# Second mixer of a two-layer decoder: memory heads one projection chunk earlier, other PSUM banks, and the sample work's forget sums and mask in other attention blocks

**Trace summary.** The page is one execution under the profiler, slowest core; times in us unless marked ns, Lnnn a source line. Parts: engine busy times, 40 slices in busy tenths (PEclk is TensorE's granted clock), DMA queues, the critical chain, the costliest instruction groups (busy, mean ns, idle before and its releaser), DMA issues.

```text
span 2110.4 us, 43919 instructions; the slowest of 8 cores (2084.7 to 2110.4 us)
## 1 busy us (share of the span) xinstructions
PE 1849.6 (88%) x15368; PEld 992.9 (47%) x15368; DVE 988.5 (47%) x2078; ACT 857.9 (41%) x1601; POOL 485.5 (23%) x532
## 2 busy tenths in 40 slices
PE   4567888899889999998978788888799999998998
PEld 2233434455445455454544445545444454544655
DVE  3444554644344455356644343423444543555544
ACT  2255442411324324423546667677543234222211
POOL 1121123011013223224431112223133232220110
PEclk8698998899989999998988898989999999999999
DMA  9733335897848767659772224465577877665992
GB/s 205 135 62 74 51 41 85 116 120 91 121 61 118 112 105 110 94 81 177 159 132 41 40 43 62 62 92 83 81 106 110 117 104 107 95 84 81 195 148 74
DMA packets 188172, 209.83 MB, mean 99 GB/s; under 512 B 13132, under 2 KB 125900, under 8 KB 187963
## 3 DMA queue, kind: packets, MB, share of 16 engines
q0 software_dynamic: 173152, 175.29, 59.5%
q1 hardware_dynamic: 14811, 31.74, 4.3%
HBM read 360.69 MB, written 20.51 MB: 181 GB/s over the span
## 4 chain that ended last, share of the span: by engine, by line
PE 73%; DVE 9%; ACT 7%; issue 6%; DMA 3%; ACTq 0%; DVEq 0%; POOL 0%; another core or an unknown queue 0%; SPq 0%; POOLq 0%
PE bank L779 30%; PE bank L795 14%; PE bank L694 3%; PE bank L1091 2%; PE bank L535 2%; DVE xn L1611 2%; PE bank L938 2%; PE bank L664 2%; PE bank L1024 2%; PE bank L757 2%; PE bank L1042 2%; DVE hT L1690 2%; ACT rstd L1191 2%; PE bank L1065 2%; PE bank L496 1%
## 5 line engine op out<-in xcount | busy, mean ns | idle before, releaser
L779 PE MATMUL bank<-xn,wgu 128*128 128x512 bf16 (+1 forms) x3520 | 670.6, 350 | 7.4 <-DVE xn L1611 4.1
L779 PEld LDWEIGHTS bank<-xn,wgu 128*128 128x128 bf16 x3520 | 312.6, 98 | 332.5 <-issue 21.4
L1690 DVE TENSOR_TENSOR hT<-bank,hT 128x512 f32<-128x512 f32 (+1 forms) x560 | 322.3, 606 | 131.4 <-PE bank L1091 64.4
L1822 DVE TENSOR_TENSOR aT<-bank,sg 128x512 bf16<-128x512 f32 (+1 forms) x220 | 133.8, 611 | 472.4 <-PE bank L779 261.8
L795 PE MATMUL bank<-aT,wdn 128*128 128x512 bf16 (+1 forms) x1760 | 339.2, 351 | 14.1 <-DVE hT L1690 12.0
L2310 POOL DMA_INDIRECT Vr<-cv,idx x128 | 124.8, 975 | 580.9 <-PE bank L694 281.9
L795 PEld LDWEIGHTS bank<-aT,wdn 128*128 128x128 bf16 x1760 | 156.3, 98 | 178.0 <-issue 25.3
L1311 ACT ACTIVATE sg<-bank 128x512 f32<-128x512 f32 (+1 forms) x220 | 116.3, 533 | 272.1 <-PE bank L779 267.4
L1547 ACT ACTIVATE PT<-bank,biasJ 128x512 bf16<-128x512 f32 (+3 forms) x320 | 179.1, 623 | 83.0 <-PE bank L1042 40.8
L2245 POOL DMA_DIRECT2D wgu<-w_gu x88 | 78.7, 901 | 362.6 <-PE bank L779 339.2
L1284 ACT ACT_TABLE_LOAD x55 | 70.6, 1283 | 172.2 <-DVE tmpS L1765 146.3
(11 more groups left out here) (281 smaller groups left out, 2193.8 us busy)
## 6 DMA issues: line engine op xcount, KB each, us to landing
wgu<-w_gu POOLq DMA_DIRECT2D x88, 512.0 KB, 11.5
wdn<-w_down POOLq DMA_DIRECT2D x20, 1024.0 KB
stg<-xp SPq DMA_DIRECT2D x16, 512.0 KB
y_p<-stg SPq DMA_DIRECT2D x16, 512.0 KB
wmkv<-w_mkv POOLq DMA_DIRECT2D x4, 1024.0 KB, 41.3
mks<-cmk POOLq DMA_DIRECT2D x16, 256.0 KB, 4.9
mvs<-cmv POOLq DMA_DIRECT2D x16, 256.0 KB, 4.4
Kr<-cmk POOLq DMA_DIRECT2D x16, 256.0 KB
```

Of the source, the lines that this page charges most:

```text
L779: mm = e.matmul(bk[:, 0:n], lhsT=WGU[l][s][:, kk, half, jj * 128:(jj + 1) * 128], rhs=xn[i][:, kk, :], start=kk == 0, stop=kk == 7)
L1690: e.tensor_tensor(out=hT[i][:, c, :], in0=B.t(key)[:, 0:n], in1=hT[i][:, c, :], op=ALU.add).then_inc(*B.drain(key))
L1822: e.tensor_tensor(out=aT[AT[p][i]][:, 2 * jb + jj, :], in0=B.t(key)[:, 0:n], in1=sg[SGS[(l, j, i)]][:, 0:n], op=ALU.mult).then_inc(*B.drai ...
```

**Timings so far.**

| What | Value |
|---|---|
| median of three runs | 2,107.93 us |
| the profiled execution's own time | 2,111.96 us |
| its span, slowest core | 2,110.4 us |
| spans of all cores | 2,084.7 to 2,110.4 us |
| TensorE busy | 1,849.6 us, 88% of the span |
| VectorE, ScalarE busy | 988.5 us, 857.9 us |
| chain that ended last | PE 73%, DVE 9%, ACT 7%, issue 6% |

**Task.**

```python
def decoder(x, q_pos, pool_prev, mem_k, mem_v, past, ...):
    for l in range(DEPTH):                                   # 2 layers
        z = rmsnorm(h, g_mix[l]) @ w_in[l]
        z_tok, z_mem = z[..., :TOK_WIDTH], z[..., TOK_WIDTH:]   # 512 | 512
        if l < N_A:
            tok, st = pool_mix(pool_prev[l], z_tok, w_pool[l], pool_scale[l])
        else:                                                # second mixer
            q = rmsnorm(z_tok.reshape(B, S, FOX_HEADS, FOX_HEAD_DIM), g_fox_q[l - N_A])
            tok = fox_attention(q, k_all, v_all, f_q, f_all, q_pos, k_pos).reshape(B, S, TOK_WIDTH)
        qm = rmsnorm(z_mem.reshape(B, S, MEM_HEADS, MEM_HEAD_DIM), g_mem_q[l])
        mo = mem_attention(qm, mem_k[l], mem_v[l]).reshape(B, S, MEM_WIDTH)
        h = h + jnp.concatenate([tok, mo], axis=-1) @ w_out[l]
        h = h + swiglu(rmsnorm(h, g_ffn[l]), w_gu[l], w_down[l])
        if l == N_A - 1:
            k_new, v_new, logf_new = shared_kv(h, g_kv, w_kv, g_fox_k, w_fg, b_fg)
            ...
            f_all = jnp.cumsum(logf_all, axis=1)
            f_q = f_all[:, -S:]

def fox_attention(...):      # per block of 128 queries
    s = q k^T * scale + (f_q[t] - f_k[s]);  masked causally;  softmax(s) @ v

def mem_attention(q, mk, mv):
    s = jnp.einsum('bqhd,bmhd->bhqm', q, mk).astype(jnp.float32) * (q.shape[-1] ** -0.5)
    p = jax.nn.softmax(s, axis=-1)
    return jnp.einsum('bhqm,bmhd->bqhd', p.astype(mv.dtype), mv)
```

**Patch.** Within a tile's projection, memory scores and exponentials move from chunks 3 to 6 to chunks 2 to 5, and memory values, denominators and outputs from chunks 4 to 7 to chunks 3 to 6. Projection chunks use banks 0, 3, 1, 2, 5, 1, 2, 5 in place of 0, 1, 2, 3, 0, 1, 0, 1. The memory values' bank is 0 in place of 2. Attention score pairs use banks (0, 3) and (1, 2) in place of (1, 3) and (2, 0). On VectorE, the mask of the samples' new keys moves from block k % 4 == 3 to k % 4 == 1, and the sums of the forget values from the end of k % 4 == 3 to the following k % 4 == 2.

```diff
--- before.py
+++ after.py
@@ -164,9 +164,9 @@
 EXTRA = (2, 3)
 MOVED = (4,)
 SHORT = (5,)
-SCORE = ((1, 3), (2, 0))
+SCORE = ((0, 3), (1, 2))
 CHUNKS = (4, 5, 6, 7, 0, 1, 2, 3)
-IPB = {4: 0, 5: 1, 6: 2, 7: 3, 0: 0, 1: 1, 2: 0, 3: 1}
+IPB = {4: 0, 5: 3, 6: 1, 7: 2, 0: 5, 1: 1, 2: 2, 3: 5}
 NSUM = {0: 9, 1: 22, 2: 30}
 OPG = {(1, o): o for o in range(8)}
 OPG.update({(2, o): g for o, g in enumerate((0, 1, 2, 4, 5, 8, 10, 11))})
@@ -581,7 +581,7 @@
                 n = TILES[i][1]
                 P2 = PM[l]
                 kn, kd = ("mn", l, i, h), ("md", l, i, h)
-                bn, bd = B.take((2,) if l else (6,), kn), B.take(SIDE if l else (7,), kd)
+                bn, bd = B.take((0,) if l else (6,), kn), B.take(SIDE if l else (7,), kd)
                 w.wait_ge(*B.empty(kn))
                 for mc in range(2):
                     w.wait_ge(*B.drained(("ms", l, i, h, mc)))
@@ -1101,10 +1101,10 @@
                     head_norm_sum(1, J, CHUNKS[g - 1])
                 if g == 1 and J:
                     turn(J - 1, 3)
-                if g >= 4:
-                    mem_values(1, J, g - 4)
                 if 3 <= g < 7:
-                    mem_scores(1, J, g - 3)
+                    mem_values(1, J, g - 3)
+                if 2 <= g < 6:
+                    mem_scores(1, J, g - 2)
             scores(J, 0)
             head_norm_sum(1, J, CHUNKS[7])
             nb = len(BLOCKS[J])
@@ -1552,10 +1552,10 @@
                 if g:
                     head_rstd(1, J, CHUNKS[g - 1])
                 head_square(1, J, c)
-                if g >= 4:
-                    den(1, J, g - 4)
                 if 3 <= g < 7:
-                    exps(1, J, g - 3)
+                    den(1, J, g - 3)
+                if 2 <= g < 6:
+                    exps(1, J, g - 2)
             block(J, 0)
             head_rstd(1, J, CHUNKS[7])
             nb = len(BLOCKS[J])
@@ -1798,10 +1798,8 @@
         def narrow_slot():
             s = count["slot"]
             count["slot"] += 1
-            step_mask(s - 2)
             step_scores(s - 1)
             step_output(s - 2)
-            step_forgets(s)
 
         def ffn(p, hook):
             l, tiles = PASSES[p]
@@ -2167,15 +2165,18 @@
                     head_norm(1, J, CHUNKS[g - 1])
                 if g == 1 and J:
                     turn(J - 1, 3)
-                if g >= 4:
-                    mem_output(1, J, g - 4)
+                if 3 <= g < 7:
+                    mem_output(1, J, g - 3)
             head_norm(1, J, CHUNKS[7])
             nb = len(BLOCKS[J])
             for k in range(nb):
                 if k % 4 == 0:
                     step_keys(count["slot"])
                 if k % 4 == 1:
+                    step_mask(count["slot"] - 2)
                     step_bias(count["slot"])
+                if k % 4 == 2 and (J or k > 2):
+                    step_forgets(count["slot"] - 1)
                 if (J, k, 1) in OPS:
                     out_proj(1, J - 1, [OPS[(J, k, 1)]])
                 if turned(J, k) is not None:
```

**Predicted.** The prediction took ScalarE as the next limit in the second mixer's projections, under a 21.2 us ceiling. It summed 8 us, 4 us and about 1 us to 13 us less, so 2,095 us, range 2,088 to 2,104 us.

**Effect.** The kernel now needs 0.84% less time.

The changed kernel takes 2,091.34 us (median), against 2,107.93 us before. The ratio is 0.9916, 95% interval 0.9897 to 0.9936, so 17.7 us less (2,107.93 x 0.0084), between 13.5 and 21.7 us. The ratio of each experiment is to the kernel before as it was timed alongside that experiment, so it is not the quotient of two medians printed in this document.

The account below looks back on a forecast made before the run.

Parts of the forecast that it names:

- the waits before chunks: Second mixer's projections: TensorE stood 9.9 us because a chunk's bank was two chunks old and undrained; expected to lose their cause.
- The ceiling and the next limit: Second mixer's projections: 21.2 us of TensorE waits at most, not expected in full because ScalarE limits next.
- Shorter full chunks: Projections: ScalarE's period per full chunk falls from 4.64 to 3.98 us; three chunks in four tiles give 8 us.
- TensorE's 6.9 us of waits before the second score pair: Projections: the pair's bank still held the last memory head; with other banks this wait was to lose its cause.
- moving the heads forward: Projections: memory heads one chunk earlier fill early gaps and relieve the last chunk, about 1 us a tile, 4 us.
- The forget sums and the mask: Attention blocks, VectorE: moved from ahead of the normalisation TensorE waited 7.2 us for, they save 1 us or so.
- The term put at nothing: Second mixer's attention blocks: said to keep TensorE busy; apart from the moved sums and mask, no saving was priced there.

**Why the prediction was right, and which term it missed.**

**The time.** Forecast 2,095 us, 13 us less, range 2,088 to 2,104; measured 2,091.34 us, a ratio of 0.9916 (0.9897 to 0.9936), 17.7 us less. Direction and range held; the size was 4.7 us short by the ratio, 3.7 us by the median. Mean of eight cores in one trace each, the four projections lost 13.0 us, the attention blocks 7.0 us and the end of the stage 1.4 us, where the prediction had 12, nothing and 1 us.

**The main cause is how far apart two uses of a PSUM bank stand.** In the projections of the second mixer, the last two chunks of a tile each used a bank that was only two chunks old. VectorE drained it late, TensorE stood 1.24 us before the chunk's matmuls, gave ScalarE the next head sum late, and ScalarE idled 0.66 us: a full chunk took 4.64 us. With uses three chunks apart it takes 3.88 us. The new banks alone (of the chunks, the memory values and the score pairs), with every head in its old place, brought the four projections from 128.1 to 117.0 us, 11.1 of the 13.0 us that the whole change took off them, and the kernel to 0.9943 (0.9913 to 0.9972) of the time before. Of these, the banks of the last four chunks alone are worth 7.2 us. In the changed kernel, three chunks' banks put back to two apart brought back the 4.64 us, twelve waits of 1.1 us, and 7.3 us of projection time. The Trainium skill says in Perfetto Trace Analysis, under Optimizing Tensor Performance, Matmuls, that independent matmul groups should rotate through different PSUM banks, so that the evacuation of one overlaps the next group's matmuls. The traces agree: the waits before chunks, 9.9 us, went to none when the banks were rotated farther.

**The ceiling and the next limit, right.** The prediction counted 21.2 us of waits and let only part of them through, because ScalarE is next. Of 21.2 us, 13.0 came out. ScalarE's work for a full chunk was put at 3.98 us and is 3.88 us. Shorter full chunks, three in each of four tiles, were to give 8 us; the kernel with only the last four chunks' banks changed gave 7.2 us.

**TensorE's 6.9 us of waits before the second score pair were hardly worth anything alone.** With only the memory values' bank changed, that wait was gone and the projections fell by 1.2 us, since the first product with the values then waited 6.3 us for ScalarE. Together with the chunk banks and the heads' earlier place the remainder came to 13.0 - 7.2 = 5.8 us, where the prediction had 4 us, for moving the heads forward. The size is near, but most of it has another source: 3.9 us come with the other new banks and the heads in their old place, since memory scores no longer take a bank that a chunk used just before (the first full chunk falls from 4.87 to 3.88 us). The heads' place is 1.9 us of it.

**The forget sums and the mask, right in size, wrong in place.** They were to shorten the 7.2 us that TensorE waits for the normalisation during the attention blocks and to save 1 us or so. That wait is still 7.2 us, and with the two steps put back in the changed kernel the attention blocks took 250.1 us against 250.0. What they save is the end of the stage, where six sums stood ahead of the last normalisation: TensorE's one wait for it before its last transposes fell from 2.7 to 0.8 us, and the tail (last product with the values to last output-projection matmul) is 18.3 to 18.9 us in the three kernels with them moved and 20.1 to 20.8 us in the five without.

**The term put at nothing is the attention blocks, where TensorE's clock rose.** The sum priced no change there. With the same idle time (30.5 and 30.2 us) they fell from 257.0 to 250.0 us in the traced executions, while the mean granted clock in them rose from 0.885 to 0.923. In tile 0's attention blocks, right behind its projection, it rose from 0.785 to 0.945 (mean of eight cores), a mixture of the two levels of 1.2 and 2.4 GHz with far less of the lower; that stretch took 1.4 of the 7.0 us less. The windows' answer for it on the profiled core before, then after (us, busy time of PE, PEld, DVE, ACT and POOL, granted clock, DMA share, GB/s):

```profile
1120.90:1145.60 24.70, 19.97 (x299) 14.77 (x297) 15.13 (x36) 14.08 (x35) 5.48 (x6) 0.78 0.47 66
```

```profile
1115.80:1138.80 23.00, 17.89 (x299) 13.15 (x298) 15.01 (x36) 14.15 (x35) 5.49 (x6) 0.87 0.46 71
```

As many matmul records, 299, take 17.89 us in place of 19.97. But 7 us is too much to put down to the clock: the two halves of the cores differ by 6 to 16 us in these blocks within one trace. Over whole executions the eight cores' mean span fell by 17.6 us (2,097.2 over 12 executions to 2,079.6 over 17, mean granted clock 0.9401 and 0.9438), and projections and tail make 14.4 us of that, which leaves about 3 us for everything else. These two sets were not timed side by side; the kernel with the sums and the mask put back was timed alongside the kernel before, and its mean span fell by 17.1 us (2,097.2 to 2,080.1, the latter over 4 executions).

**What raised the clock stays open.** It was natural to think that fewer waits did it, and in one stretch they go together: with three chunks' banks put back to two apart in the changed kernel, and so twelve waits back in the projections, tile 0's attention blocks ran at 0.69 and took 25.5 us, against 0.945 and 22.8 us. But the other three tiles took as much less, and all attention blocks together took 250.1 us, as in the changed kernel. And with the new banks alone, so with no wait before chunks (but 6.3 us of waits for ScalarE at the ends of the four projections), tile 0's attention blocks ran at 0.78, as before. So no run shows that fewer waits are worth time in the attention blocks as a whole. The same subtraction of projections and tail from the fall of the mean span leaves 3 to 5 us in the three kernels that have the memory heads one chunk earlier (the changed kernel, the one with sums and mask put back, and the one with banks two apart, this one from two executions) and 1 to 2 us in the four others. These few us go with the heads' earlier place; no run moved the heads alone, and none changed the clock alone. The Trainium skill (TensorE: Matmul & The Clock Gate, A second HAM failure mode: psum-queue depth-cycling) tells of a kernel whose short idles between matmul groups made the clock swing between its levels. Tile 0's rows with the twelve waits back, 0.69 against 0.945, agree with that; the time of the whole stage, 250.1 against 250.0 us, doesn't show a cost.

**What to carry to other kernels.**

Count how many groups of matmuls apart two uses of a PSUM bank stand, and compare that with the whole chain that drains it: here square, sum over partitions, root and scaling needed three chunks, and two cost 0.76 us on a full one (4.64 against 3.88 us). Count every user of the bank: the memory scores, which took a chunk's bank one chunk later, cost 0.99 us once a tile. Before you price a removed wait, ask which engine's list ends the stage. Where that is another engine's, a wait that goes away comes back one instruction later, as the 6.9 us did that became 6.3 us; its worth is the idle time that it caused on the limiting engine. Serial steps that nobody waits for, such as the six sums, belong behind the instruction that another engine waits for: that took one wait from 2.7 to 0.8 us.

**What the runs showed of the hardware that I had not expected.**

Tile 0's attention blocks ran at a mean granted clock of 0.945 and 0.974 in the two kernels that have both the far banks and the earlier heads, and at 0.69 to 0.785 in the six others, and took 22.8 and 22.7 us against 24.0 to 25.5 us. The kernel with three banks two apart stands at 0.69 there, with the same order as the changed kernel, and yet at 0.92 to 0.94 in the other three tiles, so that all its attention blocks took 250.1 us, as in the changed kernel. There, waits of about 1 us ahead of a stretch went with a lower clock in that stretch and with no loss over the stage. In the attention blocks one half of the cores took 6 to 16 us longer than the other in every trace, against 17.6 us for the whole change: a difference in the clock's share has to be read from all cores and many executions.
